# Query rotation summed on TensorE, and ten side steps moved to the first five pairs of heads

## The diff under test

The ten steps are reordered and stand in the first five iterations as 3, 3, 2, 1, 1 instead of 2, 2, 1, 1, 1, 1, 1, 1. The rotation is computed differently. Before, TensorE applied the rotation matrix to the queries, VectorE multiplied by cosine and sine and added the two in four instructions of 32 partitions. After, VectorE multiplies the queries by cosine and by sine first (`dve_turned`), TensorE sums both products in PSUM with two matmuls, identity and rotation matrix, and ScalarE copies the four parts of 32 partitions to their place. ScalarE's first step of an iteration goes behind its exponentials, and the step copies on VectorE all go to the end of the iteration. As the number of banks for scores and results follows `len(share)`, bank 7 joins the scores' and bank 6 the results' from the sixth iteration on instead of the ninth.

```diff
-                rest = [("rot", 0), ("uk", 0), ("rot", 1), ("uk", 1), ("uk", 2), ("uk", 3)] + [("uv", i) for i in range(4)]
+                rest = [("uk", 0), ("rot", 0), ("uk", 1), ("rot", 1), ("uk", 2), ("uk", 3)] + [("uv", i) for i in range(4)]
-                    share = [2, 2, 1, 1, 1, 1, 1, 1]
+                    share = [3, 3, 2, 1, 1]
...
@@ pe_late @@
-                    st.wait_ge(pe, "evicted", ("uq", 4 + i))
-                    mms(pe, b[:, 0:256], [(con_("rot32"), self.qR[i][:, 0:256])]).then_inc(st.pe("rot", i), 1)
+                    st.wait_ge(pe, "qcos", i)
+                    st.wait_ge(pe, "qsin", i)
+                    mms(pe, b[:, 0:256], [(ident, self.rots[i][0]), (con_("rot32"), self.rots[i][1])]).then_inc(st.pe("rot", i), 1)
@@ act @@
+                    for u in self.pair(i):
+                        self.act_exp(act, u)
                     for ev in self.between[i][0:1]:
                         self.act_late(act, ev)
-                    for u in self.pair(i):
-                        self.act_exp(act, u)
@@ act_late @@
+                elif ev[0] == "rot":
+                    st.wait_ge(act, "rot", h)
+                    for i in range(4):
+                        act.activation(self.qC[64:96, 4 * h + i, 0:256], bank[self.ro.of["rot", h][0]][32 * i:32 * i + 32, 0:256],
+                                       ACT.Copy).then_inc(st.act("qrope", 4 * h + i), 1)
+                    st.at["evicted", ("rot", h)] = st.at["qrope", 4 * h + 3]
@@ dve @@
-                    for ev in self.between[i][0:1]:
-                        self.dve_late(dve, ev)
+                    if i < 2:
+                        self.dve_turned(dve, i)
...
-                    for ev in self.between[i][1:3]:
+                    for ev in self.between[i]:
                         self.dve_late(dve, ev)
@@ dve_late @@
-                elif ev[0] == "rot":
-                    a1, a2 = self.rots[h]
-                    st.wait_ge(dve, "evicted", ("uq", 4 + h))
-                    dve.tensor_tensor(a1, self.qR[h][:, 0:256], con_("cos32"), MUL).then_inc(st.dve("qcos", h), 1)
-                    st.wait_ge(dve, "rot", h)
-                    dve.tensor_tensor(a2, bank[self.ro.of["rot", h][0]][:, 0:256], con_("sin32"), MUL).then_inc(st.dve("evicted", ("rot", h)), 1)
...
-                    for i in range(4):
-                        rr = slice(32 * i, 32 * i + 32)
-                        dve.tensor_tensor(self.qC[64:96, 4 * h + i, 0:256], a1[rr, :], a2[rr, :], ADD).then_inc(st.dve("qrope", 4 * h + i), 1)
+
+            def dve_turned(self, dve, i):
+                st = self.st
+                st.wait_ge(dve, "evicted", ("uq", 4 + i))
+                dve.tensor_tensor(self.rots[i][0], self.qR[i][:, 0:256], con_("cos32"), MUL).then_inc(st.dve("qcos", i), 1)
+                dve.tensor_tensor(self.rots[i][1], self.qR[i][:, 0:256], con_("sin32"), MUL).then_inc(st.dve("qsin", i), 1)
```

More of the change, by code:

```diff
@@ L2336, in act_late @@
                         st.wait_ge(act, "qcos", h)
-                        st.wait_ge(act, "rot", h)
+                        st.wait_ge(act, "qsin", h)
                         if not self.last:
@@ L2488, in dve_late @@
                     dve.tensor_copy(self.kC[0:64, 2 * h + 1, :], b[64:128, :]).then_inc(st.dve("evicted", ("uk", h)), 1)
-                elif ev[0] == "rot":
-                    a1, a2 = self.rots[h]
-                    st.wait_ge(dve, "evicted", ("uq", 4 + h))
-                    dve.tensor_tensor(a1, self.qR[h][:, 0:256], con_("cos32"), MUL).then_inc(st.dve("qcos", h), 1)
-                    st.wait_ge(dve, "rot", h)
-                    dve.tensor_tensor(a2, bank[self.ro.of["rot", h][0]][:, 0:256], con_("sin32"), MUL).then_inc(st.dve("evicted", ("rot", h)), 1)
-                    st.wait_ge(dve, "qcos", h)
-                    st.wait_ge(dve, "evicted", ("rot", h))
-                    for i in range(4):
-                        rr = slice(32 * i, 32 * i + 32)
-                        dve.tensor_tensor(self.qC[64:96, 4 * h + i, 0:256], a1[rr, :], a2[rr, :], ADD).then_inc(st.dve("qrope", 4 * h + i), 1)
+            def dve_turned(self, dve, i):
[3 more added lines that the diff above has]
+                dve.tensor_tensor(self.rots[i][1], self.qR[i][:, 0:256], con_("sin32"), MUL).then_inc(st.dve("qsin", i), 1)
             def dve_most(self, dve, u):
```

## The computation

```python
def _apply_rope(x, cos, sin):
    half = x.shape[-1] // 2
    x1, x2 = xf[..., :half], xf[..., half:]
    return concatenate([x1 * c - x2 * s, x1 * s + x2 * c], axis=-1)

def mla_q(cq):
    q = _heads(_rms_norm(cq, mla_q_norm) @ w_uq, C_HEADS)
    return q[..., :C_NOPE_DIM], q[..., C_NOPE_DIM:]
def mla_kv(ckv):
    ckv = _rms_norm(ckv, mla_kv_norm)
    return _heads(ckv @ w_uk, C_HEADS), _heads(ckv @ w_uv, C_HEADS)
q_c_nope, q_c_rope = mla_q(c_q)
q_c_rope = _apply_rope(q_c_rope, cos32, sin32)
k_c_nope, v_c = mla_kv(c_kv)
...
s = einsum('bqhd,bshd->bhqs', q_nope, k_nope) + einsum('bqhr,bsr->bhqs', q_rope, k_rope)
p = softmax(s * scale);  y_c = einsum('bhqs,bshd->bqhd', p, v)
```

## Baseline

| what | value |
|---|---|
| median of 3 runs | 1838.15 us |
| profiled execution, its own time | 1838.02 us |
| its span in the trace | 1836.2 us |
| PE busy | 1697.3 us, 92% |
| DVE busy | 947.9 us, 52% |
| ACT busy | 633.6 us, 35% |
| share of PE in the chain that ended last | 68% |
| first scores of the two attention stages | at 922.95 and 1526.44 us |
| scores of the ninth pair (behind the last step) | at 952.86 and 1563.61 us |
| one product of the rotation, DVE, 128 x 256 | 0.42 us |
| maxima of one pair of B heads, 128 x 256 | 0.75 us |

### One profiled run, no edit

The page is one execution under the profiler, slowest core; times in us unless marked ns, Lnnn a source line. Parts: engine busy times, 40 slices in busy tenths (PEclk is TensorE's granted clock), DMA queues, the critical chain, the costliest instruction groups (busy, mean ns, idle before and its releaser), DMA issues.

```text
span 1836.2 us, 22795 instructions
## 1 busy us (share of the span) xinstructions
PE 1697.3 (92%) x9152; PEld 1190.3 (65%) x9152; DVE 947.9 (52%) x1806; ACT 633.6 (35%) x1123; POOL 50.8 (3%) x69
## 2 busy tenths in 40 slices
PE   7999877999999689999989999999999899989997
PEld 6665633444677334436746778888888785688886
DVE  6882400102444100027478576888667867685555
ACT  2142121112241211114267546222223436755443
POOL 2000000000000000000002100000000000200000
PEclk9999999999999799999999989999999899989999
DMA  9987799999947999994310012455445131034540
GB/s 384 410 326 323 289 402 421 421 422 420 421 160 304 404 421 421 416 422 186 103 47 1 24 69 92 175 205 193 183 185 200 74 115 58 28 131 164 184 161 23
DMA packets 63444, 431.10 MB, mean 235 GB/s; under 512 B 6624, under 2 KB 10848, under 8 KB 11488
## 3 DMA queue, kind: packets, MB, share of 16 engines
q1 hardware_dynamic: 63328, 429.53, 58.8%
HBM read 427.40 MB, written 1.05 MB: 233 GB/s over the span
## 4 chain that ended last, share of the span: by engine, by line
PE 68%; DMA 12%; DVE 11%; ACT 6%; issue 2%; SPq 1%; POOL 0%; DVEq 0%; ACTq 0%; POOLq 0%
PE bank L1148 12%; PE bank L292 12%; PE bank L296 9%; DMA ring<-in_ws_dram 9%; PE bank L297 9%; PE bank L298 9%; DMA work<-in_ws_dram 3%; PE bank L331 3%; PE bank L2200 3%; DVE ring_halves L2600 3%; ACT work_halves L2593 2%; PE bank L2241 2%; PE bank L2218 2%; DVE work L438 1%; PE bank L636 1%
## 5 line engine op out<-in xcount | busy, mean ns | idle before, releaser
L296 PE MATMUL bank<-work_halves 128*128 128x512 f32 (+1 forms) x1088 | 394.2, 362 | 11.8 <-DVE HH_halves L3246 5.5
L298 PE MATMUL bank<-work_halves,ring_halves 128*128 128x512 f32 (+1 forms) x1088 | 387.1, 356 | 0.0
L297 PE MATMUL bank<-HH_halves,work_halves 128*128 128x512 f32 (+1 forms) x832 | 287.6, 346 | 0.0
L1148 PE MATMUL bank<-ring,work 128*32 128x512 f32 (+2 forms) x848 | 261.6, 656 | 18.6 <-DMA work<-in_ws_dram 8.9
L1148 PE MATMUL bank<-work 128*32 128x512 f32 (+2 forms) x688 | 225.5, 647 | 33.3 <-DMA ring<-in_ws_dram 19.8
L296 PEld LDWEIGHTS bank<-work_halves 128*128 128x128 f32 x1088 | 207.8, 191 | 46.8 <-DVE HH_halves L3246 6.0
L298 PEld LDWEIGHTS bank<-work_halves,ring_halves 128*128 128x128 f32 x1088 | 207.7, 191 | 28.7
L2600 DVE TENSOR_TENSOR ring_halves<-ring,work_halves 128x2048 fp32r<-128x2048 f32 (+1 forms) x69 | 154.6, 2258 | 43.7 <-ACT work_halves L2593 43.7
L297 PEld LDWEIGHTS bank<-HH_halves,work_halves 128*128 128x128 f32 x832 | 159.6, 192 | 20.0 <-issue 1.7
L1431 DVE TENSOR_TENSOR work<-work,bank 128x512 f32<-128x512 f32 x14 | 9.6, 688 | 301.4 <-PE bank L1148 301.4
L1148 PEld LDWEIGHTS bank<-work 128*32 128x32 f32 (+2 forms) x688 | 64.2, 136 | 127.5 <-issue 124.9
(11 more groups left out here) (386 smaller groups left out, 2482.8 us busy)
## 6 DMA issues: line engine op xcount, KB each, us to landing
ring<-in_ws_dram SPq DMA_DIRECT2D x280, 1024.0 KB, 10.3
work<-in_ws_dram SPq DMA_DIRECT2D x124, 1024.0 KB, 18.1
con<-in_con_dram SPq DMA_DIRECT2D x1, 1177.0 KB, 29.7
XX<-in_xT_dram SPq DMA_DIRECT2D x1, 1024.0 KB, 9.4
XX<-in_cT_dram SPq DMA_DIRECT2D x1, 1024.0 KB, 20.2
work<-work SPq DMA_DIRECT2D x2, 512.0 KB, 4.9
out_dram<-XX SPq DMA_DIRECT2D x1, 512.0 KB, 3.6
out_dram<-XX SPq DMA_DIRECT2D x2, 256.0 KB, 2.6
```

What stands on the lines that cost most here:

```text
L296: pe.matmul(out, l[0], r[0], start=start, stop=False)
L297: pe.matmul(out, l[0], r[1], start=False, stop=False)
L298: return pe.matmul(out, l[1], r[0], start=False, stop=stop)
L1148: m = pe.matmul(b[c, :], left[:, k, c], ring_of(self.w[i])[:, 512 * k:512 * k + 512], start=first and k == 0, stop=last and k == 3, skip_g ...
```

## Expected

TensorE was taken to set the pace, with 8.1 us of idle time worth winning. Losses of about 0.5 us in the first layer and 1.5 us in the second gave 1840.0 us, range 1834.5 to 1843.5.

## On the chip

New time over old: 1.0026, so close to no change.

The kernel took 1842.57 us after the change, median of 7 runs (1837.6 to 1846.32), against 1835.21 us of the kernel before in 7 runs beside it. The ratio is 1.0026 with a 95% interval from 1.0014 to 1.0038: slower, by about 4.8 us. The ratio is estimated from all fourteen runs and is not the quotient of the two medians, which lie 7.4 us apart.

A forecast was written before the change was run, and what follows sets the result against it.

The forecast's parts named there:

- That the time would move little and to the slower side: Whole kernel: 1840.0 us; chance 0.60 of staying within 0.2%, 0.23 of slower and 0.17 of faster by more.
- The chain at the front: Front of each layer: second rotation waits for VectorE's copies, maxima and products; some 2 us fresh idle against 1.66 us removed.
- The loss of 1.5 us in the second layer: Second layer, whose waits were smaller to begin with: net loss of 1.5 us after the gains and losses are summed.
- The loss of 0.5 us in the first layer: First layer: net loss of about 0.5 us after the gains and losses are summed.
- 1.7 us for the four added matmuls: Rotations on TensorE: four more matmuls of 256 columns, under 2.8 us in all, estimated 1.7 as they follow without a gap.
- The late pairs without fill: Sixth to eighth pairs: value expansions no longer fill them, so some idle time moves there; no separate size given.

## Afterwards

### Why the prediction was right about the front and what its sum left out

The main cause of the measured outcome (ratio 1.0026, some 4.8 us slower) is the crowded front of the second layer: TensorE stands idle there ahead of the two rotations, and its clock falls in that stretch, so that the same matmuls take longer. The two halves of the change make it together: with the old spread the kernel gains (0.9975), with the old rotation it is level (1.0002). From the first scores to those of the ninth pair the second layer took 41.62 us instead of 37.17. Of these 4.45 us, 1.76 are idle time (4.43 us instead of 2.67) and 2.69 busy time. A kernel with the same matmuls, which takes the products of both rotations in the first iteration, executed them at full clock in 34.18 us instead of 37.19. With the change in the second layer alone the kernel is slower by a ratio of 1.0022 (1.0011 to 1.0033), with it in the first layer alone by 1.0002 (0.9993 to 1.0011). Idle time alone, 1.76 us, would be a ratio of 1.0010, just below the interval of the second layer alone. The sizes within the layer are of one execution each; how often the clock falls there is not known.

- **That the time would move little and to the slower side.** The forecast was 1840.0 us, within 0.2% the likeliest. The measured 1842.57 us lies in the range given, but the ratio of 1.0026 is beyond 0.2%, and that class had a chance of 0.23 only (the interval reaches down to 1.0014). The forecast loss was 2 us, the measured one some 4.8: that the range still held owes something to luck, as its upper end left 5.4 us for effects that the sum did not name.
- **The chain at the front.** The prediction named it step by step: second key expansion behind the bank of the first, its copies ahead of the maxima, the products behind those, and the second rotation with the turn behind it waiting, about 2 us in each layer. The trace shows 2.40 us in the first and 2.13 us in the second layer. This was right, though in the second layer the maxima took 1.29 us where the count had 0.75 for both. What it did not name is that the first rotation waits for its products too, 1.04 and 1.55 us.
- **The loss of 1.5 us in the second layer.** This term was mis-sized: it measured 4.45 us. As a count of idle time it was near, 1.76 us. What the term left out is the clock. It was granted at 0.57 on average from 1527 to 1531 us, close to the lower of its two levels, 1.2 of 2.4 GHz, and a key expansion took 1.71 us instead of 1.02. With the two waits filled by matmuls whose results nobody uses, the clock stayed at 1.00 and the stretch was 2.67 us shorter. The fall begins behind the wait ahead of the first rotation, before the wait that the prediction counted; behind that one the clock falls a second time.
- **The loss of 0.5 us in the first layer.** It came out as a gain of 0.60 us, for the same omission with the other sign. The idle time rose, by 0.97 us, but TensorE was 1.57 us less busy. Before the change the clock had fallen there, to 0.72 on average from 936 to 942 us; a run in which that layer was left unchanged shows 0.72 again at that place. After the change it stays at 1.00 in that layer, in two kernels. What the fall had cost there was not measured by itself.

```profile
936.00:942.00 6.00, 5.95 (x23) 3.12 (x24) 5.18 (x18) 2.76 (x11) 0.00 (x0) 0.72 0.01 1
```

That row is of the kernel before; the clock is the third column from the end.

- **1.7 us for the four added matmuls.** The size was right: a rotation takes 1.10 us with two matmuls where one took 0.70, 1.6 us for four. They are no loss by themselves: with the steps spread as before the change and the new rotation kept, the kernel took 1831.84 us, a ratio of 0.9975.
- **The late pairs without fill.** The waits are there, small: 0.21 and 0.16 us in the second layer, 0.2 to 0.5 us each in the first, 1.45 us together. A kernel with the new spread and the old rotation has the same bare late pairs and a ratio of 1.0002. They are no main cause.

Neither half of the change is the loss. With the new rotation and the old spread the kernel gains (0.9975, interval 0.9964 to 0.9986), with the new spread and the old rotation it is level (1.0002, 0.9992 to 1.0013), both together lose (1.0026, 1.0014 to 1.0038): the rotation now needs two products of VectorE first, and the spread puts VectorE's copies and maxima ahead of just those. The changed order of the steps and places of the copies are in all three and were not tested by themselves.

The kernel with the products of both rotations early, at 1.0011 (1.0000 to 1.0023), got back a good half by the estimate, though the intervals overlap. Its second layer's stretch is 37.90 us, mostly because the clock stayed at 1.00; a wait came back, of the fourth expansion for ScalarE's copy of the rotation out of the shared bank, 1.43 us in the second layer and 1.59 us in the first. Its two stretches are shorter than before the change, so what is left of its loss in time is not explained by them.

The Trainium skill, "TensorE: Matmul & The Clock Gate", section on the HAM clock gate, says that a monitor of TensorE's activity lets either half or all of the clock's pulses through. By that rule idle time can cost twice, once as waiting and once in the matmuls behind it; the trace agrees, with 0.57 beside 1.00 in the changed second layer, and so does the run with the waits filled. It need not: the clock stayed at 1.00 behind the same wait of 1.54 us in the kernel with the products early.

### What to carry to other kernels

When an operation moves ahead of a matmul, look at what its engine does just before: a product of 0.42 us became a wait of over 2 us because copies and maxima stood in front of it in program order. Where TensorE sets the pace, price an idle stretch by the wait and by the clock that may fall behind it, and look in the rows of before for places where the clock is already low, as a change can lift it there too. Two changes made at once want a run of each alone: here the kernel without the new spread was 4.6 us faster than before, and with it was slower. And a stretch of one trace is one draw of the clock: hold it against the times of many runs before its difference is put down to an edit.

### What was not expected of the hardware

The length of one wait did not tell whether the clock would fall. It fell behind a wait of 1.90 us (granted 0.55 right after, old rotation with new spread, first layer) and did not behind one of 2.57 us in the second layer of that same kernel, nor behind one of 2.40 us in the first layer of the changed kernel. Nor did the code decide it. It fell at the same places in two traces of the changed second layer (41.62 and 41.73 us) and in two of the unchanged first (29.91 us twice). But in the stretch up to the second expansion TensorE did the same in the kernel with the products early, with the same waits, and the clock did not fall. And in a part of the program that the change does not touch, behind the same wait of 2.03 us, it fell in the trace of before (first two lines) and not in the trace after (last two):

```profile
833.98 0.47 PE L296 MATMUL bank<-work_halves 128*128 128x512 f32 x1 [2.03 <-DVE HH_halves L2031]
834.50:838.50 4.00, 4.00 (x12) 3.12 (x11) 3.89 (x12) 1.51 (x4) 0.00 (x0) 0.57 1.00 418
...
832.89 0.47 PE L296 MATMUL bank<-work_halves 128*128 128x512 f32 x1 [2.03 <-DVE HH_halves L2031]
833.40:837.40 4.00, 4.00 (x19) 3.29 (x18) 3.89 (x12) 1.50 (x4) 0.00 (x0) 1.00 1.02 422
```

What decides it stays open here.
